# Seven eighths of the output projection's first two tiles inside the last attention head, with four PSUM banks in turn

## The edit

The head 7 of the causal attention gets steps between its units: parts k = 4, 5, 6, 7, 0, 1 of the projection's tiles 0 and 1 (first half of the tokens), each as `out2k`. Behind the attention come k = 2 of these two tiles and then k = 4, 5, 6, 7, 0, 1, 2 of tile 2. The last part, k = 3, of the three tiles follows, in `wout2`; from tile 3 on a tile is made whole, as before. Tile 2's weights are rounded and get their low part inside the head, in its first half, and no longer behind it. The projection's tiles use the banks 0 to 3 in turn in place of 0 and 1, a tile waits for the bank's tile of four places earlier, and the norm's sums move from the banks 2 and 3 to 4 and 5.

```diff
--- before.py
+++ after.py
@@ -52,6 +52,7 @@
 AT_OUT, AT_GATE, AT_DOWN, AT_HALF, AT_IN2, AT_OUT2 = 23, 37, (43, 67), (91, 97), 103, 124
 
 X_FIRST = (0, 7, 2, 5)
+OUT2_ORDER = (4, 5, 6, 7, 0, 1, 2, 3)
 EARLY = 6
 FIRST = 4
 UNITS = {"S2": 0, "S3": 1, "S1": 2, "A22": 3, "S4": 4}
@@ -451,6 +452,10 @@
         put("fox", *late[2 * i], ("gate2", k))
         put("fox", *late[2 * i + 1], ("round2", k))
         put("fox", *late[2 * i + 3], ("low2", k))
+    for (h, n, u), *parts in (((7, 0, 0), (0, 4), (1, 4)), ((7, 0, 2), (0, 5), (1, 5)), ((7, 1, 1), (0, 6), (1, 6)), ((7, 1, 2), (0, 7)),
+                              ((7, 1, 3), (1, 7)), ((7, 1, 4), (0, 0)), ((7, 1, 5), (1, 0)), ((7, 1, 6), (0, 1), (1, 1))):
+        put("fox", h, n, u, *[("out2k", *x) for x in parts])
+    put("fox", 7, 0, 1, ("w", AT_OUT2 + 2))
 
     def share(job):
         kind, h, n = job
@@ -648,8 +653,11 @@
     for n in range(2):
         for j in range(KT):
             i = AT_OUT2 + 8 * n + j + 2
-            if i < N_W:
+            if AT_OUT2 + 2 < i < N_W:
                 p.add("w", i)
+            if (n, j) == (0, 0):
+                for c, k in ((0, 2), (1, 2), *[(2, k) for k in OUT2_ORDER[:7]]):
+                    p.add("out2k", c, k)
             p.add("wout2", n, j)
             if j == KT - 1:
                 p.add("last2", n)
@@ -1151,6 +1159,10 @@
             if n:
                 return hid1_out
             return early_g[i] if i < EARLY else late_h if i < 14 else hid0[0][hidden(i)]
+
+        def out2_bank(n, j):
+
+            return (8 * n + j) % 4
 
         def mix2_src(k):
             return y2[FQ + k][:, :] if k < 4 else ob[:, k - 4, :]
@@ -1559,29 +1571,44 @@
                 if part == 2:
                     x.then_inc(s["w_mm"] if n else s["half_mm"], 1)
 
+            def wout2_part(n, j, k):
+                i = AT_OUT2 + 8 * n + j
+                return three(ps[:, out2_bank(n, j), :], i % 3, k, mix2_hi[:, k, half_of(n)], mix2_lo[:, k, half_of(n)], k == 4, k == 3,
+                             skip=True)
+
+            def wout2_early(j, k):
+                if k == 4:
+                    e.wait_ge(s["w_lo"], w_no("w", AT_OUT2 + j))
+                    if j < 2:
+                        e.wait_ge(s["y2_out"], 12 + no("y2", IN2_ORDER[-1], j))
+                e.wait_ge(s["mix2_lo"], no("low2", k))
+                wout2_part(0, j, k)
+
             def wout2(n, j):
-                i, bank = AT_OUT2 + 8 * n + j, j % 2
-                e.wait_ge(s["w_lo"], w_no("w", i))
-                if 8 * n + j >= 2:
-                    e.wait_ge(s["y3_out"], 8 * n + j - 1)
-                for k in (4, 5, 6, 7, 0, 1, 2, 3):
-                    if n == 0 and j == 0:
-                        e.wait_ge(s["mix2_lo"], no("low2", k))
-                    x = three(ps[:, bank, :], i % 3, k, mix2_hi[:, k, half_of(n)], mix2_lo[:, k, half_of(n)], k == 4, k == 3)
+                c = 8 * n + j
+                if c < 3:
+                    e.wait_ge(s["mix2_lo"], KT)
+                    wout2_part(n, j, 3).then_inc(s["w_mm"], 1)
+                    return
+                e.wait_ge(s["w_lo"], w_no("w", AT_OUT2 + c))
+                if c >= 4:
+                    e.wait_ge(s["y3_out"], c - 3)
+                for k in OUT2_ORDER:
+                    x = wout2_part(n, j, k)
                 x.then_inc(s["w_mm"], 1)
 
             def y_norm(n):
 
                 summed = sums_before("yr", n) - (n == 0)
                 e.wait_ge(s["acc_made"], summed)
-                e.matmul(ps[:, 2 + n, :], ones[:, :], acc3[n][:, :], start=True, stop=False)
+                e.matmul(ps[:, 4 + n, :], ones[:, :], acc3[n][:, :], start=True, stop=False)
                 e.wait_ge(s["sq_made"], summed + n + 1)
-                e.matmul(ps[:, 2 + n, :], ones[:, :], sq3[1][:, :], start=False, stop=True).then_inc(s["norm_mm"], 1)
+                e.matmul(ps[:, 4 + n, :], ones[:, :], sq3[1][:, :], start=False, stop=True).then_inc(s["norm_mm"], 1)
 
             work = {"xsq": x_squares, "first": first_tiles, "proj": proj, "rsum": head_squares, "vprep": vprep, "max": max_unit,
                     "mrow": mrow, "sc": scores, "val": values, "gate": gate, "mk": m_keys, "mv": m_values, "mm": m_decays,
                     "ms": m_scores, "mw": m_queries, "mu": m_states, "mo": m_outputs, "mtr": m_turn, "woutk": wout_early, "wout": wout, "nr": norm, "fr": final_norm, "pg": gate_half, "pr": pair_product, "down": down, "half": half,
-                    "proj2": proj2, "wout2": wout2, "yr": y_norm}
+                    "proj2": proj2, "out2k": wout2_early, "wout2": wout2, "yr": y_norm}
             for kind, *which in plan.steps:
                 if kind in work:
                     work[kind](*which)
@@ -2017,11 +2044,12 @@
                 e.wait_ge(s["w_mm"], done(AT_OUT2 + 8 * n + j))
                 if 8 * n + j >= 2:
                     e.wait_ge(s["acc_made"], sums_before("wout2", n, j) - (j > 0))
-                e.activation(sq3[j % 2][:, :], ps[:, j % 2, :], ACT.Square).then_inc(s["sq_made"], 1)
-                e.activation(yo[:, n, j, :], ps[:, j % 2, :], ACT.Copy, scale=s_post[:, j:j + 1]).then_inc(s["y3_out"], 1)
+                bank = out2_bank(n, j)
+                e.activation(sq3[j % 2][:, :], ps[:, bank, :], ACT.Square).then_inc(s["sq_made"], 1)
+                e.activation(yo[:, n, j, :], ps[:, bank, :], ACT.Copy, scale=s_post[:, j:j + 1]).then_inc(s["y3_out"], 1)
 
             def y_norm(n):
-                inverse_root(norm_no("yr", n), 2 + n, rs3[n])
+                inverse_root(norm_no("yr", n), 4 + n, rs3[n])
 
             work = {"start": start, "cond": lambda: condition(1), "w": round_weights, "xsq": x_squares, "xr": xr, "h": h, "y1": y_out, "silu": silu, "rtab": exp_tables,
                     "rsq": head_squares, "rln": head_roots, "attend": attend, "khi": k_high, "qhi": q_high, "mrow": mrow, "sc": scores, "take": take,
```

## The computation

```python
def second_block(x, c, positions, w_ada, b_ada, g_pre, w_in, b_fgate, sinks, w_out, g_post):
    ...
        oa = forgetting_attention(qa, ka, va, fa + b_fgate[l])      # causal, 8 heads of 64
        oa = oa * jax.nn.silu(za)
        ...
        ob = sliding_window_sink_attention(qb, kb, vb, sinks[l])    # window of 128, 8 heads of 64
        ob = ob * jax.nn.silu(zb)
        y = jnp.concatenate([oa, ob], axis=-1) @ w_out[l]
        x = x + gate[:, None, :] * rms_norm_2(y, g_post[l])
    return x
```

## Baseline

| what | value |
|---|---|
| time, median of 3 runs | 2034.93 us (2027.11 to 2038.03) |
| time of the profiled execution | 2031.87 us |
| its span | 2030.0 us |
| TensorE (PE) matmul busy | 1938.0 us, 95% of the span, 8832 matmuls |
| VectorE (DVE) busy | 1210.8 us, 60% |
| ScalarE (ACT) busy | 909.5 us, 45% |
| share of TensorE in the chain that ended last | 83% |
| matmuls of the output projections' mixed values, high x high | 256, mean 398 ns busy |

### One profiled run, no edit

One profiled execution on the slowest core, in us unless ns is written; L12 is line 12 of the kernel. 1 busy time (PEld: TensorE's weight loads), 2 busy tenths in 40 slices (PEclk: granted clock), 3 DMA queues, 4 the chain that ended last, 5 costly groups with the idle time before them and its releaser, 6 DMA issues.

```text
span 2030.0 us, 23668 instructions
## 1 busy us (share of the span) xinstructions
PE 1938.0 (95%) x8832; PEld 1512.4 (74%) x8832; DVE 1210.8 (60%) x1777; ACT 909.5 (45%) x1517; POOL 103.8 (5%) x188
## 2 busy tenths in 40 slices
PE   5999999999989989999999899999999999999896
PEld 2878776656687868888888688887888887776585
DVE  4596756656485687677655445656553555445735
ACT  5543235565563552333333334434523665445642
POOL 1001100000000100111000000000011000000000
PEclk8999999999999999999999999999999999999998
DMA  8226710010203523355321643334442001003053
GB/s 312 86 74 219 244 63 11 1 53 0 94 2 120 192 84 113 135 181 174 107 73 57 233 161 129 114 124 141 155 135 73 32 32 42 22 21 136 1 176 124
DMA packets 62319, 215.60 MB, mean 106 GB/s; under 512 B 7152, under 2 KB 8304, under 8 KB 61952
## 3 DMA queue, kind: packets, MB, share of 16 engines
q1 hardware_dynamic: 42336, 140.62, 20.2%
q0 software_dynamic: 19872, 73.48, 10.0%
HBM read 176.78 MB, written 34.60 MB: 104 GB/s over the span
## 4 chain that ended last, share of the span: by engine, by line
PE 83%; DVE 7%; DMA 3%; ACT 3%; issue 3%; POOL 0%; SPq 0%; DVEq 0%; ACTq 0%; POOLq 0%
PE ps L1162 14%; PE ps L1164 14%; PE ps L1163 14%; PE ps L1308 9%; PE ps L1464 6%; PE ps L1466 6%; PE ps L1465 6%; PE ps L1284 3%; PE ps L1286 3%; DMA ada_next<-in_ada 2%; DMA w_raw<-in_weights 1%; PE ps L1249 1%; DVE w_lo L2045 1%; PE ps L1252 1%; PE ps L1171 1%
## 5 line engine op out<-in xcount | busy, mean ns | idle before, releaser
L1162 PE MATMUL ps<-h_hi,w_hi 128*128 128x512 f32 x832 | 336.4, 404 | 25.5 <-DVE h_lo L2045 14.2
L2045 DVE TENSOR_TENSOR w_lo<-w_raw,w_hi 128x1024 fp32r<-128x1024 f32 x139 | 169.8, 1224 | 270.8 <-ACT w_hi L1592 269.2
L1164 PE MATMUL ps<-h_hi,w_lo 128*128 128x512 f32 x832 | 327.3, 393 | 0.0
L1163 PE MATMUL ps<-h_lo,w_hi 128*128 128x512 f32 x832 | 327.1, 393 | 0.0
L1592 ACT ACTIVATE w_hi<-w_raw 128x1024 fp32r<-128x1024 f32 x140 | 147.4, 1056 | 248.9 <-DMA w_raw<-in_weights 247.2
L2169 DVE TENSOR_REDUCE mh<-ps 128x1 f32<-128x512 f32 (+1 forms) x224 | 140.2, 630 | 141.1 <-PE ps L1249 67.8
L1162 PEld LDWEIGHTS ps<-h_hi,w_hi 128*128 128x128 f32 x832 | 158.7, 191 | 62.1 <-DVE h_lo L2045 15.1
L1164 PEld LDWEIGHTS ps<-h_hi,w_lo 128*128 128x128 f32 x832 | 157.9, 190 | 34.4
L1163 PEld LDWEIGHTS ps<-h_lo,w_hi 128*128 128x128 f32 x832 | 158.2, 190 | 32.3 <-issue 1.4
L1162 PE MATMUL ps<-hid_hi,w_hi 128*128 128x512 f32 x352 | 138.1, 392 | 7.1 <-DVE hid_late_lo L2045 3.3
L1464 PE MATMUL ps<-t_hi,pair_S_r 128*128 128x512 f32 x352 | 137.1, 390 | 3.5 <-DVE pair_S_r L2045 2.6
(11 more groups left out here) (383 smaller groups left out, 3778.0 us busy)
## 6 DMA issues: line engine op xcount, KB each, us to landing
w_raw<-in_weights SPq DMA_DIRECT2D x140, 512.0 KB, 3.5
ada_next<-in_ada POOLq DMA_DIRECT2D x32, 512.0 KB, 5.5
ada_last<-in_ada POOLq DMA_DIRECT2D x24, 512.0 KB, 5.4
pair_gate<-in_weights SPq DMA_DIRECT2D x22, 512.0 KB, 3.6
pair_up<-in_weights SPq DMA_DIRECT2D x22, 512.0 KB, 4.6
ada_first<-in_ada SPq DMA_DIRECT2D x8, 1024.0 KB, 18.2
m_scratch<-y POOLq DMA_DIRECT2D x12, 512.0 KB, 6.0
hid_scratch<-hid_out POOLq DMA_DIRECT2D x22, 256.0 KB, 2.3
```

Of the source, the lines that this page charges most:

```text
L1162: e.matmul(o, w_hi[slot][:, tile_of(kw)], hi, start=start, stop=False, skip_group_check=skip)
L1163: e.matmul(o, w_hi[slot][:, tile_of(kw)], lo, start=False, stop=False, skip_group_check=skip)
L1164: return e.matmul(o, w_lo[slot][:, tile_of(kw)], hi, start=False, stop=stop, skip_group_check=skip)
L2045: return e.tensor_tensor(dst, src, hi.bitcast(F32), ALU.subtract)
```

## Timing with the edit

Change in run time: +0.43%.

The kernel before has a median of 2031.80 us over 20 runs, the changed one 2040.24 us (2034.57 to 2044.09) over 20. The ratio is 1.0043, 95% interval 1.0033 to 1.0053: slower by 8.7 us (6.7 to 10.8). The estimate lies inside half a per cent, the upper end of its interval just outside. The spans of the two profiled executions, 2030.0 and 2036.3 us, differ by less, since the changed kernel's execution came to its last head 2.9 us earlier, through steps that the change doesn't touch.

A forecast was written before the change was run, and what follows sets the result against it. TensorE, busiest in the last head, was taken to set the pace: -3.5 us won, +6.5 us of wait, +1 us of clock, +4 us in sum, taken as +3 on the median: 2038 us, range 2030 to 2045.

The forecast's parts named there:

- no change, a little slower: Whole kernel: +3 us on the median, no change by the half-per-cent bound; same 0.84, slower 0.11, faster 0.05.
- TensorE's wait for the fourth tile's weights: Projection after the last head: 1.4 us of closing parts over a 7.9 us load chain, so TensorE waits about 6.5 us.
- The strongest way to end slower: Fourth to sixth tile: bunched loads share queues, all three wait, 5 us more each at fourth and fifth: 2048 us; slower 0.11.
- The slow clock behind that wait: Behind TensorE's wait for the fourth tile's weights: the granted clock falls and costs 1 us or so more.
- The gain in the head: Last causal head: moved parts cover at most 5.2 us of idle time and slow clock; with VectorE's 1.22 us, 3.5 won.
- fourteen parts: Last causal head: fourteen projection parts of 0.68 us, 9.6 us of TensorE work, are moved into it.
- the wait of 0.96 us for the last low part of the mixed values: Behind the last head: this TensorE wait stays, as the third tile's seven parts stand where the first's stood.

## Looking back

### Why the prediction of "no change, a little slower" was right, and where its sum was off

**The main cause of the 8.7 us, TensorE's wait for the fourth tile's weights, was forecast and stands.** Three weight buffers take turns, and the fourth tile's load waits until the first tile is closed. In the changed kernel the first three tiles close right behind each other. The prediction said that the last eighths of the second and third tile (1.4 us) can't cover the 7.9 us from that load's issue to its low part, and that TensorE would wait 6.5 us: it waits 6.58 us. When the fourth to sixth tile were made from the first three tiles' weights, so that there was nothing to wait for, the time went from 1.0043 (1.0033 to 1.0053) of the kernel before to 1.0003 (0.9985 to 1.0021), and the trace was 9.65 us shorter from the last head's first turn to the end. When parts of only one tile were put into the last attention head, so that a whole tile lay over the load, the wait was 1.31 us and the time 1.0019 of the kernel before.

**The strongest way to end slower did not come about.** The prediction feared that the three loads, asked for together, would share the queues and make the fourth, fifth and sixth tile all wait, for 2048 us. The fourth tile's load took 5.5 us, and 5.6 us in the kernel before. The fifth and sixth tile's took 7.8 and 9.4 us, but were done in time: TensorE waited for neither, and from the fourth tile's squares to the end both kernels take 84.14 us.

**The slow clock behind that wait was named but taken too small.** The prediction gave it 1 us. The granted clock was 0.64 over the fourth tile: thirteen of its 24 matmuls follow each other after 0.43 us in place of 0.23, the 1.2 GHz level, and the tile takes 8.6 us where others take 5.46. That is 3.1 us. Behind the wait of 1.31 us, with parts of one tile in the head, the window showed 1.00.

The Trainium skill, page "TensorE: Matmul & The Clock Gate", section "What's actually happening", says that the throttled state is the default and that activity releases it; the trace agrees, since after 6.58 us of idle time the matmuls run at 0.43 us until the clock comes back within the tile. The same page of the Trainium skill, section "Wait — 56ns, not 53.3ns?", gives 426.7 and 215.7 ns from start to start of 512 columns at the two levels; the first is what this trace shows, and for the second this trace has 0.23 us, which decides here.

**The gain in the head was the step that failed.** The prediction counted 3.5 us of idle time and slow clock as covered by the parts put into the head. On balance nothing was covered: the last head grew by 8.83 us, and the parts in it are 8.2 us of work. One wait of 0.80 us did go, but the idle time and the slow clock behind it grew by more. The premise behind it, that TensorE's idle time is there to be filled, overlooked that what ends it would move too. The idle time before the turn of the row maxima ends when VectorE has made the maxima. The change also put the rounding of the third tile's weights ahead of them in VectorE's order: 1.59 us of waiting for ScalarE's high part and 1.23 us of low part. With four parts ahead of it TensorE came to that turn 2.7 us later, VectorE 3.4 us later, and the idle time went from 2.69 to 3.31 us. The prediction had the 1.22 us in its sum but neither the wait beside it nor the clock that falls again behind the idle time. When that one rounding was moved into the head's second half, the idle time was 0.49 us, the clock stayed at full speed, and the head took 24.73 us: 4.6 us less than in the changed kernel and 4.2 us more than before, for 8.2 us of parts. So the 3.5 us were there to win, by another order.

**Two small points.** The prediction put fourteen parts into the head, as the title's seven eighths of two tiles would be; the diff puts twelve there, six eighths, and two stand behind the head with the third tile's seven. And it said that the wait of 0.96 us for the last low part of the mixed values stays; those nine parts cover it, so it went.

**The sum.** Forecast: 3.5 us won, 6.5 us of wait and 1 us of clock lost, +4 us (+3 on the median). Measured from the head's first turn to the end: 0.6 us lost in the head, 6.6 us of wait, 3.1 us of clock, 0.96 us won at the last low part: +9.3 us, against +9.16 in the trace and 8.7 us (6.7 to 10.8) by the timed ratio. The side was right, and the size was too small by the head's term (4.1 us) and the clock's (2.1 us), of which the last low part gave 0.96 us back.

**Luck in the number.** The forecast of 2038 us lies only 2.2 us from the measured 2040.24, but the change in it was +3 us against +8.7. It started from the median of three runs before, 2034.93 us, which the median of 20 runs puts at 2031.80, and these 3.1 us made up for part of the change that it missed. The forecast of no change beyond half a per cent held narrowly, at 0.43%.

**What isn't shown.** No run gave the fourth tile a buffer of its own with its true weights, so a change of this kind without the wait was timed only with three tiles made from other tiles' weights: 1.0003 of the kernel before, and 0.9982 (0.9967 to 0.9997) with the rounding moved as well. Nor was the share of the residual loads in the 5.51 us of the weight DMA (330 GB/s in that stretch) measured by itself. The four banks were not put back to two in any run; the equal 84.14 us behind the fourth tile's squares speak against a cost of theirs there.

### What to carry to other kernels

Work that is pulled ahead of its consumers' last input closes in a bunch, and everything that its buffers release is then asked for at once: count how much whole work is left to lie over the first load chain behind it, here 1.4 us over 7.9. Idle time of one engine is only there to be filled if what ends it doesn't move: look at which engine ends it, and keep the change's own helpers (here a weight rounding) out of that engine's queue ahead of it. A change with both faults can look like almost no change: here the traces put 5.9 us on the one (the rounding moved) and 7.5 us on the other (only one tile ahead), in a kernel that was slower by 0.43%.

### What was not expected of the hardware

An idle time can cost more than itself, by the clock behind it. With the rounding moved later, TensorE idled 0.49 us before the turn of the last row maxima, and the clock stayed at 1.00 through the head. In the changed kernel it idled 3.31 us, and the clock fell: 0.53 in the window from 1910 to 1916 us, which begins 0.12 us before the idle time ends. The head was 4.6 us shorter with the short idle time: 2.8 us up to that turn (3.31 - 0.49), and 1.8 us behind it, which this account puts down to the clock.

The loss did not grow in step with the idle time. Over the 6 us from the end of the idle time on, the granted clock was 0.72 behind 2.69 us (the kernel before), 0.54 behind 3.31 us (the changed kernel) and 0.72 again behind 3.99 us (parts of one tile in the head). In the changed kernel the clock had fallen within the idle time already, 0.80 over it; with parts of one tile it was 1.00 over the whole idle time and fell only behind it. So what an idle time costs is not read from its length alone; why the clock fell earlier in the one case, no run here shows.
